# Low parts of 48 weight packs made on VectorE instead of GpSimd in a fused transformer kernel

### What does this kernel compute?

```python
def first_block(x, mem, ...):
    h = rmsnorm(x, norm_mix[l])
    x = x + hybrid_mixer(h, w_in[l], ...)          # h @ w_in: 1024 -> 3656
    h = rmsnorm(x, norm_mem[l])
    x = x + memory_attention(h, rmsnorm(mem, norm_memkv[l]), w_mq[l], w_mkv[l], w_mo[l])
    ...

def memory_attention(h, mem_n, w_mq, w_mkv, w_mo):
    q = (h @ w_mq).reshape(Bn, S, MEM_HEADS, MEM_HEAD_DIM)
    k, v = jnp.split(mem_n @ w_mkv, 2, axis=-1)    # 1024 -> 2048
    ...
```

### What does the change do?

VectorE subtracts for packs 0 to 50: pack 2 ahead of the first norm, pack n + 3 at the end of the mixer's slot n (30 slots), pack s + 33 in each of the 18 steps after them. GpSimd begins with pack 51. The instruction itself (128 x 1024 values) and the buffers are the same.

```diff
+LOW_TO = N_MIXER + 3 + LAST_STEP
...
-        pool.wait_ge(low_split, FIRST)
-        for n in range(FIRST, 4):
+        pool.wait_ge(low_split, LOW_TO)
+        for n in range(LOW_TO, -(-LOW_TO // 4) * 4):
             split_low(n, None)
-        with pool.Fori(1, times) as i:
+        with pool.Fori(-(-LOW_TO // 4), times) as i:
...
-        def first_low(n):
+        def pack_low(n):
             dve.wait_ge(high_split, n + 1)
-            dve.tensor_tensor(wlo[:, n, :], raw[:, n, :], whi[:, n, :].bitcast(F32), ALU.subtract).then_inc(low_split, 1)
+            dve.tensor_tensor(wlo[:, n % 4, :], raw[:, n % 2, :], whi[:, n % 4, :].bitcast(F32), ALU.subtract).then_inc(low_split, 1)
...
+        pack_low(2)
         norm(0)
...
             for r in top_rounds(n):
                 top_round(1 + r // 16, r % 16)
+            pack_low(AHEAD + n)
...
+            if s < LAST_STEP:
+                pack_low(AHEAD + N_MIXER + s)
             p = s - KV_FROM
             if 0 <= p < 16:
                 dve.wait_ge(packs_used, PACK_BASE["memory_kv"] + p + 1)
```

More of the change, by code:

```diff
@@ L1999, in _ @@
                                 cols[:, COLS["norm_g"]:COLS["norm_g"] + DC], ALU.mult))
-        def first_low(n):
+        def pack_low(n):
             dve.wait_ge(high_split, n + 1)
-            dve.tensor_tensor(wlo[:, n, :], raw[:, n, :], whi[:, n, :].bitcast(F32), ALU.subtract).then_inc(low_split, 1)
-        first_low(0)
+            dve.tensor_tensor(wlo[:, n % 4, :], raw[:, n % 2, :], whi[:, n % 4, :].bitcast(F32), ALU.subtract).then_inc(low_split, 1)
+        pack_low(0)
         for d in range(DC + 1):
@@ L2012, in _ @@
             if d == 3:
-                first_low(1)
+                pack_low(1)
             if d:
```

### What does the profiler show before the change?

One profiled execution on the slowest core, in us unless ns is written; L12 is line 12 of the kernel. 1 busy time (PEld: TensorE's weight loads), 2 busy tenths in 40 slices (PEclk: granted clock), 3 DMA queues, 4 the chain that ended last, 5 costly groups with the idle time before them and its releaser, 6 DMA issues.

```text
span 2860.8 us, 35435 instructions
## 1 busy us (share of the span) xinstructions
PE 2763.7 (97%) x12322; PEld 2180.9 (76%) x12322; DVE 1167.6 (41%) x1919; ACT 1034.3 (36%) x1579; POOL 1123.0 (39%) x477
## 2 busy tenths in 40 slices
PE   7999999999999999999999999999999989999997
PEld 5766787888887888856878888888888744788886
DVE  4766534555535223138783222222221356322212
ACT  3445534444333232251223222233222557322222
POOL 2323442444454444522314444444444420444443
PEclk9999999999999999999999999999999999999998
DMA  4323331333332323321203333332333210233233
GB/s 148 113 82 103 111 96 45 97 95 96 100 107 87 97 94 97 116 81 64 73 23 103 95 95 97 109 103 90 101 95 108 84 52 1 81 95 98 93 103 103
DMA packets 77383, 259.70 MB, mean 91 GB/s; under 512 B 8871, under 2 KB 12455, under 8 KB 77048
## 3 DMA queue, kind: packets, MB, share of 16 engines
q1 hardware_dynamic: 68976, 242.77, 27.4%
q10 hardware_dynamic: 8328, 15.88, 1.7%
HBM read 252.59 MB, written 6.03 MB: 90 GB/s over the span
## 4 chain that ended last, share of the span: by engine, by line
PE 91%; DVE 5%; issue 2%; ACT 2%; DMA 0%; ACTq 0%; SPq 0%; DVEq 0%
PE ps L741 26%; PE ps L742 26%; PE ps L743 26%; PE ps L1274 1%; PE ps L1288 1%; PE ps L1302 1%; PE ps L1280 1%; PE ps L1089 1%; PE ps L1021 0%; PE ps L1031 0%; PE ps L954 0%; PE ps L1137 0%; PE ps L955 0%; PE ps L956 0%; PE ps L939 0%
## 5 line engine op out<-in xcount | busy, mean ns | idle before, releaser
L695 POOL TENSOR_TENSOR wlo<-raw,whi 128x1024 fp32r<-128x1024 f32 x453 | 1109.0, 2451 | 1699.1 <-ACT whi L1335 1698.3
L741 PE MATMUL ps<-lin_hi,whi 128*128 128x512 f32 x2208 | 871.4, 395 | 15.7 <-DVE waves_tmp L2296 6.6
L742 PE MATMUL ps<-lin_lo,whi 128*128 128x512 f32 x2208 | 863.5, 391 | 0.0
L743 PE MATMUL ps<-lin_hi,wlo 128*128 128x512 f32 x2208 | 863.2, 391 | 0.0
L1335 ACT ACTIVATE whi<-raw 128x1024 fp32r<-128x1024 f32 x455 | 476.7, 1053 | 524.1 <-PE ps L743 476.0
L741 PEld LDWEIGHTS ps<-lin_hi,whi 128*128 128x128 f32 x2208 | 417.3, 189 | 110.2 <-issue 15.3
L742 PEld LDWEIGHTS ps<-lin_lo,whi 128*128 128x128 f32 x2208 | 417.3, 189 | 88.2 <-issue 2.6
L743 PEld LDWEIGHTS ps<-lin_hi,wlo 128*128 128x128 f32 x2208 | 417.0, 189 | 88.0
L741 PE MATMUL ps<-act_hi,whi 128*128 128x512 f32 x880 | 342.6, 389 | 0.0
L743 PE MATMUL ps<-act_hi,wlo 128*128 128x512 f32 x880 | 342.4, 389 | 0.0
L742 PE MATMUL ps<-act_lo,whi 128*128 128x512 f32 x880 | 342.3, 389 | 0.0
(11 more groups left out here) (351 smaller groups left out, 2648.6 us busy)
## 6 DMA issues: line engine op xcount, KB each, us to landing
raw<-in_packs SPq DMA_DIRECT2D x459, 512.0 KB, 3.5
table<-bias_scratch ACTq DMA_DIRECT2D x12, 256.0 KB, 2.9
bias_scratch<-biasrow ACTq DMA_DIRECT2D x16, 160.0 KB
x<-in_x_t SPq DMA_DIRECT2D x4, 512.0 KB, 7.8
out_t<-x ACTq DMA_DIRECT2D x8, 256.0 KB, 2.2
bias_scratch<-biasrow ACTq DMA_DIRECT2D x4, 320.0 KB
mem<-in_mem_t ACTq DMA_DIRECT2D x1, 1024.0 KB, 7.7
pool_count<-in_pool_count ACTq DMA_DIRECT2D x1, 1024.0 KB, 4.8
```

The costliest lines, as they stand in the source:

```text
L695: pool.tensor_tensor(wlo[:, n % 4, :], raw[:, n % 2, :], whi[:, n % 4, :].bitcast(F32), ALU.subtract).then_inc(low_split, 1)
L741: pe.matmul(target, wh, hi[:, k, :], start=(k == 0), stop=False)
L742: pe.matmul(target, wh, lo[:, k, :], start=False, stop=False)
L743: mm = pe.matmul(target, wl, hi[:, k, :], start=False, stop=(k == total - 1))
```

### How long did it take before?

| | |
|---|---|
| median of 3 runs | 2858.08 us |
| the profiled execution: time, span | 2862.86 us, 2860.8 us |
| TensorE (PE) busy | 2763.7 us (97% of the span) |
| VectorE (DVE) busy | 1167.6 us (41%) |
| ScalarE (ACT) busy | 1034.3 us (36%) |
| GpSimd (POOL) busy | 1123.0 us (39%), of it 1109.0 us in 453 low parts |
| chain that ended last | PE 91%, DVE 5%, issue 2%, ACT 2% |

### What happened to the run time?

Change in run time: +0.23%.

The changed kernel takes 2868.3 us, the median of 14 runs (2863.11 to 2871.59), against 2861.69 us for the kernel before (14 runs, 2857.74 to 2867.32). The ratio is 1.0023, with a 95% interval of 1.0014 to 1.0031: a small loss of 4 to 9 us. The profiled execution took 2866.46 us.

A forecast was written before the change was run, and what follows sets the result against it. The prediction took TensorE to bound the kernel where the change acts. Overload +3 us, shorter scalings -4 us and later evictions +2 us summed to +1 us, 2859 us, with 2850 to 2869 us for 8 cases in 10.

The forecast's parts named there:

- Forecast +1 us: Whole kernel: the sum of the predicted gains and losses, giving a time of 2859 us.
- the class (within 0.5%): Whole kernel: time within 0.5% of the kernel before, chance 0.84; faster had 0.05, slower 0.11.
- About 2 us to the later eviction of the memory's packs.: In the steps: the memory's packs are evicted later, behind the new subtraction, giving back about 2 us.
- the added work fits into its idle time: Steps and slots outside 100 to 140 us: VectorE, busy some 25 us of 40, has room for the subtractions.
- +3 us for the overload of VectorE in the slots with search rounds: From 100 to 140 us: 42.5 us of VectorE work for 40 us makes TensorE wait, +3 us.
- -4 us from the scalings that ran into GpSimd's subtractions: In the steps: with GpSimd idle, about 4 us of TensorE's 5.5 us of waits for probability scalings is won back.
- The way to a slower kernel that was named: In 22 slots with search rounds: VectorE's order delays each next eviction by 1.22 us, 2885 us; no chance of its own.

### Why the prediction had the range right and the cause wrong

The main cause of the loss: in the 18 steps behind the mixer the new subtraction, with the wait for ScalarE's rounding ahead of it, was put in front of VectorE's eviction of the memory's product, and TensorE needs that eviction before it may begin the next pack. With the two exchanged, and the same work on VectorE, the kernel took 2859.01 us instead of 2868.3 us (0.9994 of the time before instead of 1.0023), and TensorE's waits for these evictions fell from 10.0 us to 0.8 us. With the subtractions of the steps alone moved to VectorE it took 2867.96 us, the whole loss.

- **Forecast +1 us; measured +6.6 us** (4 to 9). The forecast of 2859 us with 2850 to 2869 us was for a kernel before of 2858.08 us. The time lay inside the range, at its upper edge, and the class (within 0.5%) was right. That is owed to the range's width and to errors that partly cancel: the forecast added +3, -4 and +2 us, and the waits that came were about 0, -1.8 and +7.2 us.
- **"About 2 us to the later eviction of the memory's packs."** This is the step that failed: the mechanism was named, but its size was guessed. TensorE's matmuls waited 7.2 us more for these evictions (10.0 us against 2.8 us). In a step compared in both traces the next pack's first matmul began 1.22 us later after the same instruction of VectorE. The place could have been found before: one PSUM bank serves all 16 packs of the memory, so each pack stands behind the eviction of the one before it. The size could not be read off so simply, for TensorE's other work in a step hides part of the delay: some 36 us of subtractions and waits for ScalarE (16 x 1.22 us and 16.8 us) stood ahead of the evictions, and 7 of the 16 packs did not wait.
- **The steps have idle time on VectorE, and "the added work fits into its idle time".** Wrong in kind. An engine's idle time is of use only where it lies behind what others wait for. With the subtraction behind the eviction, the work does fit: the memory's packs then took 74.70 us from first to last, in place of 81.59 us (some 1.6 us of the difference may be a higher granted clock) and of 79.46 us in the kernel before.
- **+3 us for the overload of VectorE in the slots with search rounds.** This did not come. From the mixer's third eviction to its last, the trace with GpSimd making the mixer's low parts and VectorE those of the steps took 201.85 us, and the one with VectorE making the mixer's only took 202.27 us. VectorE's busy time in the stretch from 100 to 140 us was 37.60 of 40 us, not the 42.5 us that was added up. The sum left out that VectorE's old work would shrink: the 36.38 us that VectorE was busy there before held five products of 128 x 1 values, some of which had run into GpSimd's subtractions, 5.6 us together, and with GpSimd idle they took 0.8 us. In both kernels' traces VectorE came late to its eviction in the same five slots there, and TensorE was busy all the same (39.27 us of 40 against 39.61).
- **-4 us from the scalings that ran into GpSimd's subtractions.** The collisions ended, as said (0.487 us at most, from 2.576 us). But the 5.5 us that TensorE waited for scalings were not all owed to them: 1.73 us stood behind long scalings, and 2.59 us behind short ones for which VectorE had waited for ScalarE. TensorE's waits for scalings fell only to 3.7 us, and 3.46 us of these came with the change: the first scalings stand behind a new subtraction that waited for ScalarE. With the eviction put first they were 5.1 us, hardly less than before.
- **The way to a slower kernel that was named** (each low part in a slot with search rounds delays an eviction by its 1.22 us, 2885 us) is that mechanism in the wrong place. It was the order and not the load that decided, but in the steps, not in the mixer.

Left open: with VectorE making the mixer's low parts and all of the steps left to GpSimd, the kernel came out 0 to 5 us slower (2862.83 us against 2860.57 us), where a gain had been expected. Its trace shows 2.3 us more between the mixer's last eviction and the memory's first (13.04 us against 10.71 us), and the chain that ended last runs there through the late low parts of the last slots, a load of 4.80 us that had to wait for one, and ScalarE. It shows 2.5 us more in the memory's packs as well (82.00 us against 79.46 us), but at a lower granted clock (0.94 against 0.98). No run isolates this. How much of the loss in the steps is VectorE's wait for ScalarE's rounding (16.8 us in 16 waits) and how much the 1.22 us of each subtraction was not separated either.

### What carries over to other kernels?

Before an instruction goes into the queue of an engine that is half idle, look for the next instruction behind it that another engine waits for, and put the new one after that: here two lines exchanged were worth 0.29% of the kernel, more than the whole change moved. Work whose result is needed three steps later must not stand ahead of work that is needed now, and the price is the wait it carries with it as well as its own length. Where a single buffer stands behind the releasing instruction (here one PSUM bank), the delay soon reaches the engine that waits: 9 of 16 packs waited, 10.0 us in all. And when work is moved off an engine that stood in another's way, count the time that the other gets back before adding up its new load.

### What did the runs show of the hardware?

A subtraction running on GpSimd made some of VectorE's instructions several times longer. The same scaling of probabilities took 0.38 us in the median in all kernels, but up to 2.576 us in the kernel before and 2.575 us with GpSimd making the low parts of the steps, and never more than 0.488 us in the three kernels where GpSimd was idle there. It is not a matter of size: a product of 128 x 1 values took 0.16 us in the median, up to 2.33 us where GpSimd made the mixer's low parts, and 0.161 us at most where it did not. The Trainium skill says in "SBUF — State Buffer", section "Who interferes with whom", that a VectorE instruction in a mode that uses two ports, which a scaling by a scalar can enter, shares a port pair with GpSimd, and that the one that issues first holds it for its whole instruction while the other is blocked. The trace agrees: such a scaling lost 2.1 us (2.576 less 0.487), beside a GpSimd subtraction of 2.4 us. Ending these collisions was worth little by itself: with the eviction first and no collision left in the mixer or the steps, the kernel was level with the one before.
